# Products of ones by ones on the TensorE in front of nine waits of a decoder layer

**Profile.** The page is one execution under the profiler, slowest core; times in us unless marked ns, Lnnn a source line. Parts: engine busy times, 40 slices in busy tenths (PEclk is TensorE's granted clock), DMA queues, the critical chain, the costliest instruction groups (busy, mean ns, idle before and its releaser), DMA issues. The chain is left out here.

```text
span 1088.7 us, 43551 instructions; the slowest of 8 cores (1058.3 to 1088.7 us)
## 1 busy us (share of the span) xinstructions
PE 975.7 (90%) x19726; PEld 883.4 (81%) x19726; DVE 564.9 (52%) x1614; ACT 420.7 (39%) x934; POOL 82.0 (8%) x66
## 2 busy tenths in 40 slices
PE   0689998769899999999899999999997996999997
PEld 0688985568788788888788888888886996999997
DVE  4731014526767767767577767767774622111003
ACT  3440314336444544555445555555443221211003
POOL 0122310011000000000000000000000000000000
PEclk9898999979989999999899999999997998999999
DMA  8035222030100100100100100100006108999920
GB/s 246 13 95 186 68 65 92 1 146 2 61 5 4 64 5 6 62 4 7 62 3 7 63 4 6 63 4 25 5 3 260 58 6 274 341 342 345 361 94 21
DMA packets 18512, 94.70 MB, mean 87 GB/s; under 512 B 3196, under 2 KB 10376, under 8 KB 11928
## 3 DMA queue, kind: packets, MB, share of 16 engines
q1 hardware_dynamic: 18328, 91.91, 24.6%
HBM read 90.00 MB, written 1.90 MB: 84 GB/s over the span
## 5 line engine op out<-in xcount | busy, mean ns | idle before, releaser
L120 PE MATMUL psum<-h_high,rwkv_w_high_k 128*128 128x384 f32 (+1 forms) x192 | 76.6, 399 | 6.9 <-DVE rwkv_w_low_k L1096 6.9
L113 ACT ACT_TABLE_LOAD x57 | 73.1, 1283 | 10.6 <-DVE att_stat L584 5.0
L120 PE MATMUL psum<-h_high,rwkv_w_high_v 128*128 128x384 f32 (+1 forms) x192 | 76.3, 397 | 0.0
L121 PE MATMUL psum<-h_low,rwkv_w_high_v 128*128 128x384 f32 (+1 forms) x192 | 63.1, 328 | 2.3 <-issue 2.3
L1458 PEld LDWEIGHTS psum<-rwkv_X,x 32*32 32x32 f32 x4352 | 47.2, 106 | 21.2 <-issue 8.9
L1458 PE MATMUL psum<-rwkv_Gs,rwkv_XQ 32*32 32x32 f32 x4352 | 59.6, 196 | 5.1 <-issue 4.6
L122 PE MATMUL psum<-h_high,rwkv_w_low_v 128*128 128x384 f32 (+1 forms) x192 | 63.0, 328 | 0.0
L121 PE MATMUL psum<-h_low,rwkv_w_high_k 128*128 128x384 f32 (+1 forms) x192 | 63.0, 328 | 0.0
L122 PE MATMUL psum<-h_high,rwkv_w_low_k 128*128 128x384 f32 (+1 forms) x192 | 62.9, 327 | 0.0
L1598 PE MATMUL psum<-end_x_gain,end_ring 128*128 128x132 f32 x544 | 62.7, 276 | 0.0
L1458 PE MATMUL psum<-rwkv_X,x 32*32 32x32 f32 x4352 | 58.2, 195 | 4.5 <-DVE rwkv_X L1200 2.4
(11 more groups left out here) (318 smaller groups left out, 2498.5 us busy)
## 6 DMA issues: line engine op xcount, KB each, us to landing
end_ring<-in_w_ff SPq DMA_DIRECT2D x14, 2048.0 KB, 35.9
panel_raw<-in_panels SPq DMA_DIRECT2D x10, 1024.0 KB, 6.5
x<-in_w_kv SPq DMA_DIRECT2D x8, 1024.0 KB, 5.1
gate_tiles<-in_w_gates SPq DMA_DIRECT2D x4, 2048.0 KB, 17.6
x<-in_w_r SPq DMA_DIRECT2D x8, 512.0 KB, 6.8
end_ring<-in_w_out SPq DMA_DIRECT2D x2, 2048.0 KB, 26.7
x<-in_w_ff SPq DMA_DIRECT2D x2, 2048.0 KB, 38.2
end_ring<-in_w_mix SPq DMA_DIRECT2D x3, 1280.0 KB, 15.4
```

The lines of the kernel that those rows point to most:

```text
L113: self.nc.scalar.preload_act_table_set(name)
L120: nc.tensor.matmul(out, w_hi, x_hi, start=k == 0, stop=False)
L121: nc.tensor.matmul(out, w_hi, x_lo, start=False, stop=False)
```

**Starting point.**

| | us |
|---|---|
| median of the runs | 1093.62 |
| lowest run | 1092.89 |
| the profiled execution | 1090.48 |
| its span, slowest core (6) | 1088.7 |
| its span, fastest core (2) | 1058.3 |
| TensorE busy, core 6 | 975.7 (90%) |
| VectorE busy, core 6 | 564.9 (52%) |
| ScalarE busy, core 6 | 420.7 (39%) |
| mean granted TensorE clock, core 6 / core 2 | 0.961 / 0.978 |

**Reference program.**

```python
def decoder_layer(x, p, wkv0, shift0, kv_caches, prm):
    h = rmsnorm(x, norm_mix)
    z = h @ w_in                                  # 1024 -> RWKV, attention and gate columns
    z_rwkv, z_q, z_k, z_v, z_gate = jnp.split(z, [...], axis=-1)
    rwkv_out, wkv_T, shift_T = rwkv_branch(z_rwkv, shift0, wkv0, ...)
    for gi in range(N_GROUPS):                    # windows 128, 512, 2048; dilations 1, 4, 16
        o, l = dilated_attn_prompt(qg, kg, vg, d, n_back)   # or dilated_attn_sample
    attn = softmax(lses)-weighted sum of the groups' outputs
    mixed = gates[..., :D_MODEL] * (rwkv_out @ w_branch_rwkv) + gates[..., D_MODEL:] * (attn @ w_branch_attn)
    x = x + mixed @ w_out
    x = x + jnp.square(jax.nn.relu(rmsnorm(x, norm_mlp) @ w_ff1)) @ w_ff2
    return x + jax.nn.sigmoid(rmsnorm(x, norm_ple) @ w_ple_gate) * (p @ w_ple), ...

# the RWKV-7 recurrence, per head: S_t = S_{t-1} diag(w_t) + (S_{t-1} a_t) b_t^T + v_t k_t^T ; y_t = S_t r_t
# d_model 1024, 1024 prompt rows, 8 sample sequences of 4 rows, one layer, all float32
```

**Change tried.** In front of nine waits the TensorE makes products of the constant 128 x 128 tile of ones by itself, in float32. They go to a PSUM bank whose next real user begins with a fresh accumulation; nothing reads them. The numbers of products are fixed: 23, 30, 25, 7 and 9 before the jobs 0 and 1 and the first jobs of the panels v2, v0 and q2; 5, 4 and 15 before the transposes of the heads 0, 1 and 3; 24 at the start of the recurrence's stage. That is 142 in all. Before head 3 there is one more wait, on ScalarE's copy out of the bank that they write.

```diff
+def keep_busy(nc, out, ones, n):
+
+    for _ in range(n):
+        nc.tensor.matmul(out[:, 0:P], ones, ones, start=True, stop=True)
...
         jobs = projection_jobs()
+        panel_at = lambda name: [j[0] for j in jobs].index(PANELS.index(name))
+        BUSY_BEFORE = {0: 23, 1: 30, panel_at("v2"): 25, panel_at("v0"): 7, panel_at("q2"): 9}
...
                     elif n >= 6:
                         pe.wait_ge(root, 5 if n == 7 else 3)
+                    keep_busy(nc, bank(n), cst[1]("ones"), BUSY_BEFORE.get(n, 0))
                     if i < CUT:
                         pe.wait_ge(cut_low, i + 1)
...
         GR = -(-KBLOCKS // 4)
+        BUSY_BEFORE = {0: (7, 5), 1: (6, 4), 3: (4, 15)}
...
                 def turn(h):
+                    if h == 3:
+                        act_m.wait(pe, ("turned", 2, GR - 2))
+                    if h in BUSY_BEFORE:
+                        bank, n = BUSY_BEFORE[h]
+                        keep_busy(nc, psum[:, bank, :], ones, n)
                     vec_m.wait(pe, ("scaled", h))
...
             @block.tensor
             def _(pe):
+                keep_busy(nc, ahead("k", 0), cst("ones"), 24)
                 pe.wait_ge(zero, ZEROED)
```

More of the change, by code:

```diff
@@ L459, in project, with attend @@
     return keys
-def attend(nc, top, psum, keys, vt, vs, q, mask, kc, vc, smask, attn, ident, load_first_weights, tables):
+def attend(nc, top, psum, keys, vt, vs, q, mask, kc, vc, smask, attn, ident, ones, load_first_weights, tables):
     with ExitStack() as ctx:
@@ L1766, in program @@
                                [(mask, ins["mask"]), (kc, ins["kc"]), (vc, ins["vc"]), (smask, ins["smask"])], tables)
-                attend(nc, ctx, psum, keys, vt, vs, q, mask, kc, vc, smask, attn, cst("ident"), lambda sp: kv_weights(sp, ins, weights_at[0], 0, kv_in), tables)
+                attend(nc, ctx, psum, keys, vt, vs, q, mask, kc, vc, smask, attn, cst("ident"), cst("ones"), lambda sp: kv_weights(sp, ins, weights_at[0], 0, kv_in), tables)
             rwkv(nc, ctx, ins, outs, psum, high, low_h, own, stacked, gate_low, shift0, shift_sb, vec_sb, mu1, ka1, cst, mixer, gates, gate_tiles, weights_at, matrix_at, kv_in,
```

**Estimate beforehand.** The prediction took TensorE to set the pace between a few waits in the first 260 us. Of about 18 us of lost clock some 11 were left; 11 - 1 - 1.5 gave about 8.5 us saved, so 1085 us, range 1077 to 1093.

**Outcome.** The kernel now needs 1.5% less time.

| | before | after |
|---|---|---|
| time, us | 1092.9 and 1093.6 | 1077.2 (1076.4 to 1078.2) |
| ratio | | 0.9854, 95% interval 0.983 to 0.9877 |
| the profiled execution, us | 1090.48 | 1076.91 |
| its span on the slowest core | 1088.7 (core 6) | 1075.1 (core 1) |
| its span on core 6 | 1088.7 | 1071.1 |

Some executions of each kernel ran slower on one die (of the kernel before those of 1129 and 1153 us), and neither they nor such a die's cores are in any comparison here. The kernel is 1.5% faster, 16 us, where 8.5 were forecast; the interval reaches from 13 to 19 us, as the kernel before has only two times here. In two later sets of executions it took 1091.5 us (mean of 14, from 1086.9 to 1096.3) and 1095.2 us (mean of 4).

A forecast was written before the change was run, and what follows sets the result against it.

The forecast's parts named there:

- two deductions in the sum for the front: In the first 260 us: 1 us off for the attention's other engines and 1.5 us off for overrunning products.
- about 18 us of lost clock in four windows: First 260 us: clock loss that can come back, 4.4, 3.3, 3.3 and 6.8 us, together about 18 us.
- a good third for the low clock inside the waits: Taken off 18 us for costless low clock in waits and one uncovered dip near 248 us, leaving some 11 us.
- 1 us for the attention: Attention: VectorE and ScalarE hold part of the chain, so a faster TensorE meets its next wait; 1 us off.
- 1.5 us for products that overrun: All nine places: products nearly fit their waits but overrun by some tenths in places; 1.5 us charged in all.
- Nothing later gives it back: Behind the front: the gain of about 8.5 us is kept, since the recurrence and the trunk follow on TensorE.
- The core read for the forecast: Core 6, with whose waits the forecast compared those of other cores.
- The forecast's way to the other side: On cores with shorter waits, products at 1.2 GHz take 0.54 us each; nine delays of about a microsecond end near 1102 us.

**Why the prediction was right and wrong.**

The kernel became 16 us faster (0.9854 of 1093 us, interval 0.983 to 0.9877); 8.5 us were forecast. The main cause is the clock of the TensorE, as forecast. With the same 142 products at the same nine places, but each cut to 32 x 32 by 32 columns, the clock fell nearly as before (0.75, 0.89, 0.89 and 0.83 in the four front stretches read) and the kernel took 1086.6 us, 0.9955 of the kernel before. With the full products the clock stood at 1.00 in all of them, and the kernel was at 0.9854. The difference, some 11 us by the ratios and 9 by the times, is what holding the higher level is worth.

Where the 7.5 us between 8.5 and 16 lie: 2.7 us in the front, where 11.2 us had come back on the longer cores at the recurrence's first decay rates; 1.0 us behind that, on the mean of these cores; 1.4 us because the slowest core stood nearer to that mean after the change; and 2.4 us because the two times of the kernel before lie above its profiled execution (1093 for 1090.5 us). The last two are chance as far as the record goes.

Point by point:

- The forecast said that the clock falls around each gap and stays low into the work behind it. That was right. The longer cores stood at the lower level for 35 us before the recurrence began; with the change it was 0. The Trainium skill's page "TensorE: Matmul & The Clock Gate", section "Part 1: The HAM clock gate", states that an idle array is clocked at 1.2 GHz; by that rule the trace agrees, 0.50 of 2.4 GHz while the TensorE stood idle at 40 to 42 us on core 6.
- The forecast said that no wait is removed, but that all are filled. Right: the wait of 7.6 us ahead of the first key job became 6.86 us of products and 0.94 us of waiting. At the start of the recurrence 1.7 us of 6.9 stayed unfilled, ahead of the products.
- The step that failed is the size of two deductions in the sum for the front. From about 18 us of lost clock in four windows the forecast took off a good third for the low clock inside the waits, then 1 us for the attention and 1.5 us for products that overrun, and kept 8.5. The first of these came out: some 11 us were left by it, and 11.2 us had come back on the longer cores at the first rates, just past the last of the nine places. That the two agree is in part luck, as the third was a guess. The other two, 2.5 us together, should have been near nothing: nothing of them is missing from the 11.2 us.
- The charge for overruns came of a misread row. The forecast took the 276 ns that one record of a product of 132 columns lasts for its pace. But records overlap: in the same row 544 of them were busy for 62.7 us, 0.115 us each, and a product leaves two, which makes 0.23 us. That is what the products took (6.86 us for 30). So the trains were shorter than forecast, and on core 6 seven of the nine ended with 0.1 to 0.9 us still to wait.
- "Nothing later gives it back" held, and so nearly did the silence on anything later that adds to it: in the mean of the four longer cores 1.0 us came behind the first rates (11.2 us there, 12.2 at the end). The core read for the forecast is an exception, with 6.2 us of its 17.6 there. The products make the instruction stream longer, so its waits for instructions, and the dips of the clock behind them, fall elsewhere. The longer cores stood at the lower clock for 28 us in the recurrence's stage, against 38 before, but little time came of it.
- The 5 us that came with the small products are not settled. Their profile has 2.1 us of them ahead of the recurrence and none in its stage. Ahead of the recurrence the lower clock had shrunk from 35.2 to 30.0 us on the longer cores, worth up to 2.6 us, so that small products may do a little of what the full ones do. The rest may be the moved stream; no run parts the two.
- The additional wait before head 3 was not tried by itself.
- The forecast's way to the other side, products at 1.2 GHz that hold up the jobs, did not come about. Fewer full products came nearest to a loss: with 64 products more in the stream but only 50 full ones for 79 at three of the places, the clock fell again ahead of the recurrence and the time was 0.9872 of the kernel before, some 2 us above that of the change and still 14 us under the kernel before.

**What to carry to other kernels.**

Where the TensorE sets the pace between a few known waits, read the granted clock behind each wait and not only the wait. Here 35 us at the lower level, ahead of the recurrence, cost 11 us that came back. Products that nothing reads, sized to end just ahead of the release, brought it back without moving the release. Take their pace from a row's busy time over its count and not from the duration of one record. Fill the wait with full-size products, since small ones in the same number left 30 of the 35 us at the lower clock. And judge any insertion of instructions by its whole run: it moves every later wait for instructions. Between the kernels tried here, the stretch behind the first rates took from 840.0 to 844.8 us, with 841.0 before the change.

**What the runs showed of the hardware that was not expected.**

- Waits of 1 to 5 us in which TensorE waits for nothing that the profile shows recur at steps of about 127 records of products; they are longer at some steps than at others, and in the kernel before a wait of 2.3 us was followed by 10 us of lower clock. With 64 records more in the stream a wait moved from 361 to 282 us on core 6; with 128 more it came at 366 us, and the clock's dip went with it. The page's queue of instruction loads is the likely place: 156 packets and 2.56 MB before, 16.4 KB each, and 158 packets and 2.59 MB after. That the waits are for these loads is inferred from their steps, not shown.
- The records of the clock begin late, at 31.6 us on core 6 before the change, and a window ahead of that shows 1.00. The same products took 0.29 us up to 31.5 us and 0.16 us behind it: at the start of a trace the products' own pace tells the clock.
- In each pair of cores 0 and 1, 2 and 3, 4 and 5, 6 and 7 of the profiled change, one core ended 17 to 22 us after the other, and which one it was changed from execution to execution. Some 5 us of it are one wait of the trunk: core 6, one of the longer, waited 6.9 us for its first merge weights after the change, and core 7 1.5 us. The view of the waits of TensorE, core 6, after:

```profile
PE psum L1614 <- DMA end_ring<-in_w_mix: 6.9, 2, 4.6
```
